# Routing in fewer and earlier steps, projection in thirds, final rows in place

## What was changed

- The projection's chunks are 368, 360 and 360 columns, each in a bank of its own; a tile is moved out in three pieces (gate tiles) or four (all others, since the sample rows start inside the third chunk).
- VectorE makes the choice for row tiles 0 to 6 between `h_rows(7)` and `h_rows(8)`, and for the last two after the last logits.
- Ranks: totals are made once along a row and once down a column; 32 partitions compare 32 totals each, a product with ones counts, and a second product reads start and capacity out of a table by rank. `eid` lies on 32 partitions.
- The slot lists follow directly on the one-hots' product; gates, overflow lists and `ngroups` come behind `slots_ready`, and list numbers are turned by a transposition on TensorE.
- The loop over overflow lists stands inside one `If(groups > 0)` on each engine.
- Final rows are written over the first loaded row of their tile, with one semaphore for all writes and no ring.

```diff
+        CHT = [(0, 368), (368, 728), (728, T)]
+        CUTS = [(0, 368, 0), (368, 728, 512), (728, TP, 1024), (TP, T, 1024 + TP - 728)]
...
+        yrow = [og[i][0] for i in range(NT)]
...
-                return sp.value_load(eid[0:1, VISIT[n]:VISIT[n] + 1], min_val=0, max_val=E - 1)
+                return sp.value_load(eid[VISIT[n]:VISIT[n] + 1, 0:1], min_val=0, max_val=E - 1)
...
-                for lo, hi in CH:
+                for b, (lo, hi) in enumerate(CHT):
...
-                    mm = te.matmul(AB[j % 2][:, lo:hi], wring[:, j % 4, k * P:(k + 1) * P], xn[:, k, lo:hi],
+                    mm = te.matmul(AB[j % 2][:, 512 * b:512 * b + hi - lo], wring[:, j % 4, k * P:(k + 1) * P], xn[:, k, lo:hi],
...
             te.wait_ge(rt_dve, RT["pre"])
+            te.matmul(psB[:, 0:E], ones, pre[:, NT, :], start=True, stop=True)
+            te.matmul(psB[0:E, E:E + 1], pre[:, NT, :], ones[:, 0:1], start=True, stop=True).then_inc(rt_pe, 1)
             te.matmul(psA[:, 0:NT * E], upper, asg, start=True, stop=False)
-            te.matmul(psA[:, 0:NT * E], ones, pre[:, 0:NT, :], start=False, stop=True)
-            te.matmul(psB[:, 0:E], ones, pre[:, NT, :], start=True, stop=True).then_inc(rt_pe, 1)
+            te.matmul(psA[:, 0:NT * E], ones, pre[:, 0:NT, :], start=False, stop=True).then_inc(rt_pe, 1)
+            te.wait_ge(rt_dve, RT["above"])
+            te.matmul(psB[:, 512:512 + E], ones[0:E, :], above[0:E], start=True, stop=True).then_inc(rt_pe, 1)
+            te.wait_ge(rt_dve, RT["scaled"])
+            te.matmul(psB[:, 1024:1024 + 2 * E], ones[0:E, :], scaled[0:E], start=True, stop=True).then_inc(rt_pe, 1)
...
-            te.wait_ge(slots_ready, 1)
+            te.wait_ge(rt_dve, RT["spill"])
+            te.transpose(psB[0:1, 0:BLOCKS], blk_col[0:BLOCKS], ident[0:BLOCKS, 0:BLOCKS]).then_inc(rt_pe, 1)
             turn_rows(0)
...
-                ve.tensor_tensor(sg[:, n, :], AB[n][:, 0:T], rms, ALU.mult).then_inc(g_moved, 1)
+                for b, (lo, hi) in enumerate(CHT):
+                    last = ve.tensor_tensor(sg[:, n, lo:hi], AB[n][:, 512 * b:512 * b + hi - lo], rms[:, lo:hi], ALU.mult)
+                last.then_inc(g_moved, 1)
...
+            for i in range(NT - 1):
+                h_rows(i)
...
+            chosen(0, NT - 2)
+            h_rows(NT - 1)
+            chosen(NT - 2, NT)
...
-            above = cmp[:, 0:E * E].rearrange("p (e n) -> p e n", n=E)
-            linkr(ve.tensor_tensor(above, bc(rank, 1, E), bc(rank, 2, E), ALU.is_gt))
-            linkr(ve.tensor_reduce(rank, above, AX.X, ALU.add))
-            linkr(ve.tensor_tensor(is_rank, bc(rank, 2, E), bc(e32, 1, E), ALU.is_equal))
...
+            linkr(ve.tensor_scalar(above[0:E], key_row[0:E], key_col[0:E], None, ALU.is_lt), "above")
+            ve.wait_ge(rt_pe, 3)
+            linkr(ve.tensor_scalar(is_rank[0:E], psB[0:E, 512:512 + E], e_col[0:E], None, ALU.is_equal))
+            linkr(ve.tensor_tensor(by_rank[0:E], is_rank[0:E], e32[0:E], ALU.mult))
+            linkr(ve.tensor_reduce(eid_col[0:E], by_rank[0:E], AX.X, ALU.add))
+            linkr(ve.tensor_copy(eid[0:E], eid_col[0:E]), "ranked")
...
+            linkr(ve.tensor_tensor(gs, m2, m1, ALU.subtract), "dm")
+            linkr(ve.tensor_tensor(d4, lgt[:, :, 0:G], bc(m4, 2, G), ALU.subtract), "d4")
+            ve.wait_ge(rt_pe, 5)
+            linkr(ve.tensor_scalar(slotc, psC[:, 0:NB], 2.0 * T, None, ALU.add))
...
+            ve.tensor_copy(slot_in, slotm)
+            ve.tensor_copy(slot_out, slotc).then_inc(slots_ready, 1)
...
-            with po.Fori(0, OVG) as i:
-                with po.If(groups > i):
+            with po.If(groups > 0):
+                with po.Fori(0, OVG) as i:
+                    with po.If(groups > i):
...
-                if i >= 3:
-                    ve.wait_ge(s_yo[i % 3], 16 * (i // 3))
```

More of the change, by code:

```diff
@@ L87 @@
 P5 = {"mags": 10, "angles": 18, "tables": 77, "picks": 82, "w": 94, "cc": 100, "g": 106}
-RT = {"d4": 2, "dm": 22, "pre": 37, "ranked": 44, "spilled": 61, "listed": 67}
+RT = {"pre": 56, "above": 58, "ranked": 62, "scaled": 63, "dm": 85, "d4": 86, "spill": 92, "gates": 102}
 class Steps:
@@ L269, in encoder_step @@
         destf = rt.take(2 * NT).rearrange("p (k i) -> p k i", k=2)
-        nblk, bend, base, cap, rank, moved = (rt.take(E) for _ in range(6))
-        eidf = rt.take(max(E, BLOCKS))
+        nblk, bend, base, cap, spill, moved = (rt.take(E) for _ in range(6))
+        e_col, key_col, rank_col, eid_col, blk_col = (rt.take(1) for _ in range(5))
+        tab_col, key_row = rt.take(2), rt.take(E)
+        above, is_rank, by_rank = (rt.take(E) for _ in range(3))
+        scaled = rt.take(2 * E)
         slotf = rt.take(OVG + 1)
@@ L286, in encoder_step @@
         ia = Arena(ints)
-        eid = ia.take(E)
+        eid = ia.take(1)
         spill_eid = ia.take(BLOCKS)
@@ L316, in encoder_step @@
         s_og = [sem(f"expert_rows{i}_back") for i in range(NT)]
-        s_yo, s_gfin = [sem(f"y_rows{k}_out") for k in range(3)], sem("g_final_in")
+        s_yo, s_gfin = sem("y_rows_out"), sem("g_final_in")
         zeroed = sem("zeroed_and_tail_copied")
@@ L584, in _ @@
             sp.wait_ge(s_gfin, 16)
-            for k in range(3):
-                sp.wait_ge(s_yo[k], 16 * 3)
+            sp.wait_ge(s_yo, 16 * NT)
         @block.tensor
@@ L1727, in _, with h_rows @@
             group_norm(1)
-            for i in range(NT):
+            def h_rows(i):
                 M = NTOK[i]
-                if i == 0:
-                    ve.wait_ge(s_out, 16 * 8)
-                    ve.wait_ge(s_gffn, 32)
                 ve.wait_ge(wo_pe, i + 1)
@@ L1783, in _ @@
-            linkr(ve.tensor_tensor(asg, flat[0], flat[1], ALU.add))
-            linkr(ve.memset(pre[:, 0, :], 0.0))
-            for i in range(NT):
-                linkr(ve.tensor_tensor(pre[:, i + 1, :], pre[:, i, :], asg[:, i, :], ALU.add),
-                      "pre" if i == NT - 1 else None)
-            ve.wait_ge(rt_pe, 1)
-            e32 = col("iota", 0, E)
-            linkr(ve.scalar_tensor_tensor(out=rank, in0=psB[:, 0:E], scalar=float(E), in1=e32, op0=ALU.mult,
-                                          op1=ALU.subtract))
@@ new lines, in _ @@
+            ve.wait_ge(rt_pe, 3)
[3 more added lines that the diff above has]
+            linkr(ve.tensor_copy(eid[0:E], eid_col[0:E]), "ranked")
+            for m in range(2):
+                last = ve.tensor_scalar(scaled[0:E, m * E:(m + 1) * E], is_rank[0:E], tab_col[0:E, m:m + 1], None,
+                                        ALU.mult)
@@ L1811, in _ @@
+            linkr(last, "scaled")
+            ve.wait_ge(rt_pe, 4)
+            ve.tensor_copy(cap, psB[:, 1024 + E:1024 + 2 * E])
+            linkr(ve.tensor_copy(base, psB[:, 1024:1024 + E]))
+            linkr(ve.tensor_tensor(spill, psB[:, 0:E], cap, ALU.subtract))
+            c3 = cmp.rearrange("p (e n) -> p e n", n=THR)
+            linkr(ve.tensor_tensor(c3, bc(spill, 2, THR), bc(col("thr", 0, THR), 1, E), ALU.is_gt))
             linkr(ve.tensor_reduce(nblk, c3, AX.X, ALU.add))
```

318 lines of the change are left out of this document (161 added, 157 removed).

## The program it belongs to

```python
proj = rmsnorm(x, g_mix) @ w_in                 # split into the mixers' inputs
...
hn = rmsnorm(h, g_ffn)                          # 1088 rows
lg = hn @ w_group;  grp = argmax(lg)            # 4 groups
p_grp = softmax(lg)[grp]
le = (hn @ w_expert)[grp]                       # 8 experts in the group
top_l, top_i = top_k(le, 2)
gate = softmax(top_l) * p_grp
# every row goes to 2 of 32 experts: (silu(x @ w_gate[e]) * (x @ w_up[e])) @ w_down[e]
h = h + sum(gate * expert_rows)
y = rmsnorm(h, g_final)
```

## Baseline

| what | us |
|---|---|
| median of 3 runs | 1341.45 (1341.34 to 1341.64) |
| the profiled execution | 1337.1 |
| its span on the core | 1335.3 |
| TensorE busy | 1165.3 (87%) |
| VectorE busy | 443.1 (33%) |
| ScalarE busy | 230.9 (17%) |
| POOL busy | 68.7 (5%) |
| mean granted clock of TensorE | 0.93 |

### Its profile

How to read it: one execution, slowest core, us unless ns; L and a number is a source line. 1 busy time by engine, 2 the same in 40 slices (tenths; PEclk the granted TensorE clock), 3 DMA queues, 4 the chain that set the end, 5 groups by cost and what they waited for, 6 DMA issues and landing times.

```text
span 1335.3 us, 17331 instructions
## 1 busy us (share of the span) xinstructions
PE 1165.3 (87%) x6967; PEld 537.2 (40%) x6967; DVE 443.1 (33%) x910; ACT 230.9 (17%) x437; POOL 68.7 (5%) x120
## 2 busy tenths in 40 slices
PE   6999999999977879799952799989998999998647
PEld 3555556567534544355522233333332333332212
DVE  3599985601165561211138001010010001010106
ACT  3300022014344442211110000000000001000003
POOL 0000000000011110000000000100100100100000
PEclk9999999999977887799975799999999999999969
DMA  6121131012030001112107989999999999899946
GB/s 260 32 89 48 49 69 29 1 55 67 18 126 1 1 0 52 48 51 71 61 8 261 399 313 414 415 411 413 413 411 414 413 399 401 316 406 413 369 181 240
DMA packets 71568, 271.69 MB, mean 203 GB/s; under 512 B 10432, under 2 KB 15232, under 8 KB 62912
## 3 DMA queue, kind: packets, MB, share of 16 engines
q1 hardware_dynamic: 65440, 252.73, 49.4%
q0 software_dynamic: 6048, 17.83, 3.4%
HBM read 251.17 MB, written 23.55 MB: 206 GB/s over the span
## 4 chain that ended last, share of the span: by engine, by line
PE 70%; DMA 10%; DVE 7%; SPq 7%; ACT 3%; issue 2%; POOLq 0%; DVEq 0%; ACTq 0%
PE psA L993 15%; PE psA L608 10%; PE psB L608 9%; PE psB L1018 8%; SPq L530 6%; DMA arena<-in_w_down 5%; PE psB L922 4%; PE psA L922 4%; DMA arena<-in_w_up 3%; PE psC L736 2%; PE psC L922 1%; PE psC L978 1%; PE psA L829 1%; PE psB L776 1%; DVE arena L1656 1%
## 5 line engine op out<-in xcount | busy, mean ns | idle before, releaser
L993 PE MATMUL psA<-arena 128*32 128x512 f32 x2688 | 304.1, 608 | 28.0 <-DMA arena<-in_w_up 26.2
L993 PEld LDWEIGHTS psA<-arena 128*32 128x32 f32 x2688 | 88.8, 112 | 227.3 <-issue 223.4
L1018 PE MATMUL psB<-arena 128*32 128x512 f32 x1344 | 151.5, 599 | 10.9 <-DMA arena<-in_w_down 10.9
L608 PE MATMUL psA<-arena 128*128 128x512 f32 (+1 forms) x384 | 129.3, 494 | 10.7 <-DVE arena L1371 10.7
L1876 DVE TENSOR_TENSOR arena<-psA,arena 128x512 f32<-128x512 f32 x21 | 14.5, 692 | 342.3 <-ACT arena L1324 342.3
L608 PE MATMUL psB<-arena 128*128 128x512 f32 (+1 forms) x384 | 126.1, 486 | 0.0
L608 PEld LDWEIGHTS psA<-arena 128*128 128x128 f32 x384 | 65.3, 194 | 73.6 <-issue 73.6
L1490 DVE SCALAR_TENSOR_TENSOR psC<-arena,params,psC 128x1024 f32<-128x1024 f32 x70 | 89.8, 1283 | 0.0
L608 PEld LDWEIGHTS psB<-arena 128*128 128x128 f32 x384 | 64.1, 191 | 61.7 <-issue 61.6
L1018 PEld LDWEIGHTS psB<-arena 128*32 128x32 f32 x1344 | 43.2, 110 | 103.7 <-issue 101.6
L1324 ACT ACTIVATE arena<-psA 128x512 f32<-128x512 f32 x21 | 12.5, 597 | 369.5 <-PE psA L993 369.5
(11 more groups left out here) (400 smaller groups left out, 1130.8 us busy)
## 6 DMA issues: line engine op xcount, KB each, us to landing
arena<-in_w_gate SPq DMA_DIRECT2D x128, 512.0 KB, 12.3
arena<-in_w_up SPq DMA_DIRECT2D x128, 512.0 KB, 16.2
arena<-in_w_down SPq DMA_DIRECT2D x64, 1024.0 KB, 18.0
arena<-in_w_cm SPq DMA_DIRECT2D x16, 512.0 KB, 3.7
arena<-expert_rows SPq DMA_DIRECT2D x16, 512.0 KB, 10.6
arena<-in_xT SPq DMA_DIRECT2D x8, 544.0 KB, 9.2
arena<-in_w_out SPq DMA_DIRECT2D x1, 4096.0 KB, 12.1
arena<-in_x_rows SPq DMA_DIRECT2D x8, 512.0 KB, 4.4
```

The lines of the kernel that those rows point to most:

```text
L608: mm = te.matmul(AB[j % 2][:, lo:hi], wring[:, j % 4, k * P:(k + 1) * P], xn[:, k, lo:hi], start=(k == 0), stop=(k == KT - 1))
L993: mm = te.matmul(psA[tile, at:at + FF], xgT[:, k, tile], w[o % RG][:, k, :], start=(k == 0), stop=(k == KT - 1))
L1018: mm = te.matmul(psB[tile, n * 512:(n + 1) * 512], hT[:, k * P + c * TW:k * P + c * TW + TW], wd[o % RD][:, k, n * 512:(n + 1) * 512], sta ...
```

## On the chip

Faster: a run takes 2.3% less time than it did.

The changed kernel takes 1308.7 us in the median (1307.4 to 1310.8) against 1341.4 (1337.7 to 1341.6) before: a ratio of 0.9766, 95% interval 0.9753 to 0.978. 1310.3 was forecast. Its profiled execution took 1307.4 us (span 1305.5), that of before 1337.1 (1335.3): 29.8 us between the spans. The medians differ by 32.7, since the profiled execution of before lay 4.3 under its median and that of the changed kernel only 1.4.

What follows compares the result with a forecast made beforehand. TensorE carries 70% of the chain, with VectorE, DMA and the SP queue limiting in places, so each stage was priced separately. Gains 6.7 + 15.9 + 6.5 + 2.0 = 31.1 us off 1341.45 give 1310.3 us, range 1304 to 1320.

Steps and rivals of the forecast that it cites:

- the sum of 31.1: Whole kernel: the four gains 6.7, 15.9, 6.5 and 2.0 us added up.
- Projection, 6.7 forecast: Projection in thirds: S5 step 5.6 us earlier, less 1.7 for the clock, plus 2.8 behind it; range 4.5 to 9.
- the term of the clock: Projection, after TensorE's pause before the first S5 step: 32 products at a lower clock lose 1.7 us.
- The added pieces on VectorE: Projection: eight more eviction pieces on gate and input tiles, 0.1 us each, 0.8 in the net.
- Routing, 15.9 forecast: Last logits to experts' stage: slots 16.7 us earlier, less 0.8 for a slower gather; range 13.5 to 17.
- The choice: Routing: seven tiles' choice fits VectorE's 11.97 us idle; two tiles' 23 links remain, saving 5.2 us.
- the rival of a gather queueing behind the weights: Experts' stage: first gather lands only near 739, not 726; 13 us back, 1323.5 us; chance 6%.
- a gain above 18 would be cut: Experts' stage: weights keep up just enough with TensorE 15.9 us earlier; a gain above 18 would be cut.
- Loops, 6.5 forecast: After the last scatter: skipping the overflow lists' empty loops gains 6.5 us of 8.8; range 4 to 7.7.
- the bound: Scatter's landing to SP's first result-row load: at most 2.3 us stay, for register loads, branch and semaphores.
- The rival of a jump as dear as the loop: Overflow lists: a jump past the loop waits as long as 13 turns; 6.5 us do not come, 1316.8; chance 12%.
- Final rows, 2.0 forecast: Final stage: without the ring the waits for written rows go, gaining 2.0 us; range 0 to 2.2.

Runs made afterwards that it cites:

- the filled pause: The changed kernel plus 9 products of 360 columns, result unread, on TensorE just before the first S5 step: 1305.5 us.
- the kernel with old chunks: The changed kernel with the projection's chunks of before (512, 512, 64): 1314.7 us.
- the late choice: The changed kernel with the choice for all nine row tiles after the last logits, as before: 1312.0 us.
- four k parts: The changed kernel with the eight S5 steps four k parts later in TensorE's order: 1297.6 us.
- the kernel with the ring: The changed kernel with final rows again in a ring of three places, each waited for until written: 1310.0 us.
- the slots later: The changed kernel with 48 linked narrow instructions on VectorE in front of the slot lists: 1316.6 us.

## Afterwards

### Why the prediction was right, and where it was not

The span fell by 29.8 us, 1.3 less than the sum of 31.1, and the median by 32.7, 1.6 more than it. That the median came so near was in part luck: the prediction added 4.35 us between a profiled execution and the median, and for the changed kernel this was 1.4.

**Projection, 6.7 forecast, 3.75 measured.** The mechanism was right: TensorE comes too early at L635, VectorE sets the time, the clock falls. Step by step: a tile takes 14.63 us in the chain (forecast 14.7; 15.52 in the earlier trace rows).

```profile
264.97 14.63 PE psB L613 x48
```

That is 0.89 less per tile, where 0.77 was taken, and tile 0 gained 1.3 and not 0.9. So TensorE came to the step at 201.96 and not at 203.5. The prediction put tile 0's share to the lower clock level. Before the change its first 12 products did take 6.78 us and the next 12 took 4.04, but the granted clock reads 1.00 from 9 to 18 us, so the cause is not shown. VectorE was to come 3.1 earlier and came 2.6: its wait for ScalarE at L1508 was to fall to 1.4 and stayed at 2.65, which its start, 1.3 earlier and not 0.9, and cheaper pieces made up for in part. The step began at 208.04 (207.6 forecast), and the pause was 6.08 us and not 4.0. What failed is the term of the clock, 1.7 us: it was taken from one stretch behind a pause of 3.71 us, and the pause here left two, 4.3 us in all, as the filled pause showed. That is 2.6 of the difference of 2.95; the step, 0.4 later than forecast, is the rest.

The added pieces on VectorE were taken at 0.1 us each. Each of the two gate tiles took 1.41 us in three pieces, and 1.28 in one in the kernel with old chunks: 0.065 for each added piece. The Trainium skill (VectorE: DVE Perf Modes, the section on the TRN2 errata) has a fixed term of 58 cycles for VectorE instructions from SBUF and 120 from PSUM, and about 150 as measured: 0.06, 0.125 and 0.156 us at 0.96 GHz, an estimate. These pieces read PSUM, so the trace lies at half of that row. Against the section's advice of wide tiles the thirds pay, 3.6 us net, since TensorE is what they shorten.

**Routing, 15.9 forecast, 16.14 measured.** The choice gained 5.3 (5.2), but 1.6 of that is the gates' part, which the late choice leaves out as well; experts' numbers came 10.7 earlier (11.0), slots 16.7 (16.7). The gather met weights in flight but took 7.76 us against 9.04; 9.8 was forecast, and the rival of a gather queueing behind the weights is out. So the first products came 18.1 earlier, and 1.9 of that were given back: SP's first load comes 10.7 earlier, and from it to the last scatter 560.3 us pass instead of 565.7, since empty stretches near the stream's start closed (0.05 in the earlier trace rows, 0.66 from 760 to 764 us now). That is 16.1 in all, and the stream ends the stage. The forecast said that the weights would keep up just enough and that a gain above 18 would be cut; the cut sits at 16. The sum came out right by luck: a gather too dear by 2 us made up for a limit too high by 2.

**Loops, 6.5 forecast, 6.99 measured.** From the last scatter to the load 12.3 to 13.4 us pass in the three traces with loops, 5.6 to 6.2 in the eleven without. 1.3 us are left from landing to load, where 2.3 were the bound. The rival of a jump as dear as the loop is out. The Trainium skill (Runtime: NRT & Kernel Launch, Instruction fetch mechanics) has a taken branch out of the fetched pages wait for a fetch. Whether POOL's jump leaves them no run here shows; the 1.3 us are the most that it can cost on this path.

**Final rows, 2.0 forecast, 2.56 measured,** of which 0.2 lie between the load and the end of the first product (10.37 us against 10.57). The mechanism is shown by the wait, which is gone here and back with the ring. The size is uncertain: without ring and loops this stretch took 45.4 to 47.4 us.

### What to carry to other kernels

Before shortening one engine's work in a stage where a second one is nearly as busy, find the first place where the two meet, and move that meeting as part of the same change: here four k parts brought 10.5 us on top of the 3.6 that the thirds had left (the move with the old chunks was not run). A pause of TensorE is priced at its length and at the clock behind it. When loads run at full rate to the end of a stage, ask what starts them and what empties them; in these runs the stage's length followed those two.

### What was not expected of the hardware

- Behind a pause of 6.08 us TensorE's granted clock was 0.50 from 206.7 to 213.5 us and again from 223.7 to 227.1, with TensorE busy without a gap from 208 on. Products that nobody reads, put into the pause, kept it at 1.00 throughout. Behind the pause of 2.57 us in the kernel with the ring its mean was 0.56 from 1290 to 1293 us; behind the 2.03 us of the earlier trace rows it stayed at 1.00.
- Thirteen empty turns of a loop cost some 7.0 us on the path (0.54 a turn; 12.3 to 13.4 us with them, 5.6 to 6.2 without), the jump past it at most 1.3.
- A gather in a full weight stream was not slower than one that started where the stream had stood empty: 7.76 against 9.04 us (7.69 to 8.19 in the other runs, but 9.31 with the slots later).
